# A gated ConvFFN's sigmoid: two ScalarE passes replaced by an addition and a power on GpSimd

**Profile.** One profiled execution on the slowest core, in us unless ns is written; L12 is line 12 of the kernel. 1 busy time (PEld: TensorE's weight loads), 2 busy tenths in 40 slices (PEclk: granted clock), 3 DMA queues, 4 the chain that ended last, 5 costly groups with the idle time before them and its releaser, 6 DMA issues.

```text
span 2371.7 us, 39245 instructions; the slowest of 8 cores (2359.6 to 2371.7 us)
## 1 busy us (share of the span) xinstructions
PE 1875.0 (79%) x10676; PEld 853.4 (36%) x10676; DVE 1357.2 (57%) x2885; ACT 1429.3 (60%) x2296; POOL 216.0 (9%) x224
## 2 busy tenths in 40 slices
PE   5998686788876787779878778887877888866795
PEld 2554344344333233333333333333333333323342
DVE  2332565465565445776767455564745555574686
ACT  1222343265665576687875768897677989834462
POOL 1000000000000000111110001111000111100131
PEclk9999787699897688899998899999889999988897
DMA  9898461011113463456354211212321121241342
GB/s 153 204 207 227 113 118 47 16 42 40 40 40 79 134 136 72 101 134 141 77 138 137 99 39 65 81 54 81 125 98 45 46 89 54 81 147 67 109 142 80
DMA packets 60816, 230.82 MB, mean 97 GB/s; under 512 B 7152, under 2 KB 25152, under 8 KB 43584
## 3 DMA queue, kind: packets, MB, share of 16 engines
q0 software_dynamic: 18704, 87.41, 18.6%
q1 hardware_dynamic: 37552, 138.79, 16.8%
q10 hardware_dynamic: 4352, 2.10, 0.3%
HBM read 223.79 MB, written 59.64 MB: 120 GB/s over the span
## 4 chain that ended last, share of the span: by engine, by line
PE 44%; DVE 16%; ACT 15%; issue 14%; DMA 8%; DVEq 1%; ACTq 1%; POOL 0%; SPq 0%; POOLq 0%
PE PS L893 9%; PE PS L504 7%; PE PS L991 5%; ACT ARENA L1176 5%; PE PS L885 4%; PE PS L852 3%; ACT ARENA L1172 3%; PE PS L836 3%; PE PS L856 3%; DMA xur<-ARENA 2%; PE PS L871 2%; DMA ARENA<-w_in 2%; ACT ARENA L1341 1%; DVE ARENA L1708 1%; ACT ARENA L1033 1%
## 5 line engine op out<-in xcount | busy, mean ns | idle before, releaser
L893 PE MATMUL PS<-ARENA 128*128 128x512 bf16 (+1 forms) x2080 | 438.5, 364 | 48.1 <-DVE ARENA L1778 29.4
L1172 ACT ACTIVATE ARENA<-PS 128x1024 f32<-128x1024 f32 (+4 forms) x333 | 299.8, 900 | 173.7 <-PE PS L839 102.2
L1270 ACT ACTIVATE ARENA<-PS 128x1024 bf16<-128x1024 f32 (+3 forms) x320 | 287.6, 899 | 69.2 <-PE PS L856 62.4
L1176 ACT ACTIVATE ARENA<-ARENA 128x1024 bf16<-128x1024 f32 (+4 forms) x333 | 310.8, 933 | 1.3
L504 PE MATMUL PS<-ARENA 128*128 128x512 bf16 (+1 forms) x1096 | 275.8, 408 | 29.0 <-DVE ARENA L1366 11.0
L893 PEld LDWEIGHTS PS<-ARENA 128*128 128x128 bf16 x2080 | 189.3, 102 | 270.3 <-issue 100.0
L1678 DVE TENSOR_TENSOR ARENA<-ARENA 128x1024 bf16<-128x1024 bf16 (+3 forms) x288 | 176.9, 614 | 121.4 <-ACT ARENA L1176 87.3
L836 PE MATMUL PS<-ARENA,KT 64*128 64x512 bf16 (+3 forms) x640 | 160.6, 370 | 63.1 <-ACT ARENA L1270 62.5
L991 PE MATMUL PS<-ARENA 128*128 128x512 bf16 (+1 forms) x748 | 182.0, 395 | 29.3 <-DVE ARENA L1814 29.3
L1331 ACT ACTIVATE ARENA<-PS,CONVP 128x512 f32<-128x512 f32 (+1 forms) x220 | 151.4, 699 | 87.3 <-PE PS L893 70.6
L1953 POOL TENSOR_TENSOR ARENA<-ARENA 128x512 f32<-128x512 f32 (+1 forms) x88 | 143.9, 1636 | 583.5 <-DVE ARENA L1803 583.4
(11 more groups left out here) (192 smaller groups left out, 2242.5 us busy)
## 6 DMA issues: line engine op xcount, KB each, us to landing
ARENA<-w_up SPq DMA_DIRECT2D x30, 1024.0 KB, 5.0
ARENA<-lnp POOLq DMA_DIRECT2D x24, 512.0 KB, 6.2
ARENA<-w_dn SPq DMA_DIRECT2D x12, 1024.0 KB, 4.9
ARENA<-w_up POOLq DMA_DIRECT2D x10, 1024.0 KB, 10.8
w_up<-ARENA SPq DMA_DIRECT2D x10, 1024.0 KB, 5.7
xur<-ARENA SPq DMA_DIRECT2D x8, 1024.0 KB, 18.3
ARENA<-xur SPq DMA_DIRECT2D x8, 1024.0 KB, 5.2
ARENA<-xo POOLq DMA_DIRECT2D x16, 512.0 KB, 7.3
```

The lines of the kernel that those rows point to most:

```text
L893: ins = pe.matmul(PS[:, b, 0:n], wslot(*wkey)[:, kc, fc * 128:(fc + 1) * 128], XT[:, kc, c0:c0 + n], start=kc == 0, stop=kc == 7)
L1172: act.activation(out=EXPZ_of(z, rows), in_=z, func=AF.Exp, scale=0.125).then_inc(*mark("expz", *key))
L1176: act.activation(out=sp, in_=EXPZ_of(z, rows), func=AF.Ln, bias=1.0, scale=1.0).then_inc(*mark("sp", *key))
L1270: act.activation(out=ATT[it["x"]][:, :, it["q0"]:512], in_=z_of(it), func=AF.Exp, scale=0.125).then_inc(*read_mark("z", *it["job"]))
```

**Starting point.**

- time, median of 2 runs: 2434.56 us (2381.62 and 2487.5)
- time of the profiled execution: 2373.2 us
- its span, slowest core: 2371.7 us
- TensorE busy: 1875.0 us (79%)
- ScalarE busy: 1429.3 us (60%)
- VectorE busy: 1357.2 us (57%)
- GpSimd busy: 216.0 us (9%)
- GpSimd's product L1953, 88 of them: 143.9 us

**Task.**

```python
def conv_ffn(x, conv_past, w_up, conv_w, conv_b, w_down):
    t = x.shape[1]
    u = x @ w_up
    u_pad = jnp.concatenate([conv_past.astype(u.dtype), u], axis=1)
    c = conv_b
    for j in range(CONV_W):
        c = c + conv_w[j] * u_pad[:, j:j + t]
    a, g = jnp.split(c, 2, axis=-1)
    return (jax.nn.silu(a) * g) @ w_down, u_pad[:, -(CONV_W - 1):]
```

**Change tried.** After the first exponential the logarithm and the second exponential on ScalarE are dropped. GpSimd, behind its product of a and g, waits for the exponential, adds 1 in place, and raises the result to the power of minus one, whose exponent is a constant column broadcast over the tile.

```diff
+    NEG1 = CF[:, 27:28]
...
                 act.activation(out=e, in_=CB[0][ch % 2][:, 0:n], func=AF.Exp, scale=-1.0).then_inc(*mark("ea", s, ch))
-                act.wait_ge(*after("ea", s, ch))
-                act.activation(out=e, in_=e, func=AF.Ln, bias=1.0, scale=1.0).then_inc(*mark("la", s, ch))
-                act.wait_ge(*after("la", s, ch))
-                act.activation(out=e, in_=e, func=AF.Exp, scale=-1.0).then_inc(*mark("sig", s, ch))
...
                 pool.tensor_tensor(out=g_, in0=a_, in1=g_, op=ALU.mult).then_inc(*mark("ag", s, ch))
+                pool.wait_ge(*after("ea", s, ch))
+                e = SA[ch % 2][:, 0:n]
+                pool.tensor_scalar(out=e, in0=e, scalar1=1.0, scalar2=None, op0=ALU.add).then_inc(*mark("la", s, ch))
+                pool.wait_ge(*after("la", s, ch))
+                pool.tensor_tensor(out=e, in0=e, in1=NEG1.to_broadcast([128, n]), op=ALU.pow).then_inc(*mark("sig", s, ch))
...
+    cf[:, 27] = -1.0
```

**Outcome.** The edit cost 317.9% of the run time.

| | before | after |
|---|---|---|
| time, median | 2434.56 us (2 runs, 2381.62 to 2487.5) | 9941.22 us (2 runs, 9928.84 to 9953.6) |
| span of the profiled execution | 2371.7 us | 9927.3 us |
| ScalarE busy | 1429.3 us | 1336.8 us |
| GpSimd busy | 216.0 us (9%) | 7760.3 us (78%) |

The change makes the kernel 4.18 times as long (ratio 4.1791, 95% interval 4.1481 to 4.2102). In some executions the cores of one die run at a lower clock and the time is longer, as in the run of 2487.5 us; every ratio here leaves such runs out.

What follows compares the result with a forecast made beforehand. VectorE was taken to pace the last stage and ScalarE the stages before. Losses of 154 us (last stage), 194 us (stages before) and 66 us (first attended stage) made +414 us on 2373 us: 2790 us, range 2390 to 3600.

Steps and rivals of the forecast that it cites:

- the price of the power: GpSimd's power in each gate: a logarithm, product and exponential by arithmetic, some six passes of 1.27 us, 7.6 us.
- How the extra time passes on: Of 8.6 us more per gate, the last stage hides some 1.6 us; the stages before pass on two thirds, 5.7 us.
- the prediction's own shares: Growth per gate: 7 us for 22 in the last stage, 4.4 for 44 before, 3 for 22 in the first attended stage.
- GpSimd and VectorE excluding each other: VectorE's small addition, its product into HT and the attention's product, with two SBUF operands, would wait behind GpSimd's power.
- ScalarE's relief: Two ScalarE passes of 0.63 us dropped per gate: at most 83 us in the first three stages, nothing in the last.
- The strongest rival: Power costs no more than the product, 1.27 us; 83 us gained outweigh some 30 lost: 2320 us; chance of faster 0.08.
- both passes lie on the path: GpSimd's addition and power both stand between the convolution and VectorE's product into HT, 8.6 us more per gate.
- what the last stage hides: In the last stage some 1.6 us of the 8.6 us added per gate can be hidden, leaving 22 x 7 = 154 us.
- who sets the pace in each stage: VectorE in the last stage's gate phase (busy 109.0 of 136 us), ScalarE in the stages before (165.17 of 190 us).
- The addition: GpSimd's added addition in each gate, between the convolution and VectorE's product into HT, taken for about 1 us.

**Why the prediction was wrong.**

The direction was right, the size was not: 2790 us forecast, with a range to 3600, and 9941.22 us measured.

**Main cause.** GpSimd's power takes 81.94 us on 128x512 float32 elements, 160 ns a column, 88 times, and everything of the gate waits for it: 7436.9 us of powers in a span that grew by 7555.6 us. With the power made a product of the same operands, and nothing else, the instruction took 1.04 us and the kernel 2528.72 us; with the power on half of the columns each took 41.15 us and the kernel 6253.68 us.

**The step that failed: the price of the power.** The prediction built it from six passes of GpSimd's product, 1.27 us each, 7.6 us, with room for a factor of three. It is 65 products (81.94 / 1.26), 10.8 times the estimate. Neither the count of six nor the pricing of a power in passes of a product came from a row. The Trainium skill, "GPSIMD Engine Reference", section 3.1, gives about 2.6 cycles for an element of a two-input operation; at its 1.2 GHz that makes, as an estimate, 1.11 us for 512 columns, and the product took 1.26 us here. At the same clock the power's 160 ns a column are 192 cycles, again an estimate. How those cycles are spent inside is left open. They did not depend on the data at hand: the 66 powers on 512 columns of each of the eight cores lie within 0.01 us of each other. The exponent was -1 in all of them.

**How the extra time passes on.** The prediction let the last stage hide 1.6 us of the added step and the stages with attention pass on two thirds of it. The first held: a gate of the last stage grew by 82.3 us, for 83.5 us of power and addition, so 1.2 us were hidden. The second failed: a gate of the third stage, which has attention, grew by 82.9 us for the same 83.5, and one of the first stage, with 576 columns, by 94.2 for 93.9. The buffers of the chunks are double, and the other engines had no work for so long: between two of its matmuls TensorE stood still for up to 84 us in the third stage. With the measured 83.5 us a gate the prediction's own shares give about 22 x 82 + 44 x 54 + 22 x 54 = 5370 us more, 2200 short. Nor do the shares hold for a short step. With a product in the power's place the two added passes are 2.5 us; against the kernel with ScalarE's two passes dropped and nothing in their place, a gate of the third stage took 2.8 us longer (at a mean granted clock of 0.91 and not 1.00), and one of the last stage 0.8 us.

**GpSimd and VectorE excluding each other.** The prediction had VectorE's two-operand operations wait behind the power for its whole length. This was wrong: VectorE's small addition that met a power was held until 1.06 us after the power's start at 512 columns and 0.64 us at 256, and one that started 1.1 to 1.3 us behind the start ran at its usual 0.17 us. Later in a full-tile power VectorE started none, so what it would meet there is not shown. With an unread power of 4.15 us added to each gate of the kernel before, VectorE's products on 512 columns inside it kept their 0.69 us and the kernel became 0.6% slower. The cause of the loss is VectorE's wait for the power's result (7573.1 us), not contention. The Trainium skill, "SBUF — State Buffer", section "SBUF: two separate sides", says that the shared pair of ports is held for the whole instruction. For GpSimd's product the trace agrees (VectorE's product started with it took 1.79 us and not 0.69); for the power the measurement differs, as VectorE got in after 1.06 of 81.94 us, and the measurement decides.

**ScalarE's relief.** The prediction put it at up to 83 us in the three stages that ScalarE paces and at nothing in the last. The mechanism was right and the size two thirds: with the two passes dropped and nothing put in their place the kernel took 2316.83 us and not 2372.55, 56 us less, and the last stage, which VectorE paces, kept its 21 gates' time (108.3 us and not 108.8).

**The strongest rival.** It said that at a product's price the kernel would take 2320 us. That was wrong too: with a product in the power's place it took 2528.72 us. The rival had the last stage lose 30 us and the three stages with attention gain 83. The last stage lost 17 us (125.6 and not 108.8 from its first product to its last), but the three others, measured so, lost 116 us in place of gaining. The rival charged GpSimd's passes there to GpSimd's idle time. But they stand in series between the exponential and VectorE's product: 1.50 us of addition and 1.04 us of product replace two ScalarE passes of 0.63 us, they queue behind GpSimd's other product, and the product in the power's place holds VectorE back (its small addition, met 0.13 us behind the start, ended 1.06 us after it). VectorE waited 217.4 us for GpSimd, against 99.2 us for ScalarE before, and ScalarE 127.5 us for VectorE, against 16.5. VectorE's product into HT also took 1.28 us in the mean on 512 columns, against 0.81. Taking all 93.8 us of the products in the power's place off the loss of 155 us would still leave a loss. That even a power for nothing would not pay in this order of work is argued from that; no run shows it.

**What held.** That both passes lie on the path, what the last stage hides, and who sets the pace in each stage. The addition was taken for 1 us and took 1.57, which is small beside the power. The range was the other fault: no row priced the one term that carried the sum, and a factor of three around a guess is not a bound.

**What to carry to other kernels.**

An operation that no row of the trace prices can't be bounded by counting passes of a simple one: measure it alone on one tile first, for here a power on GpSimd cost as much as 65 products. Work moved from a busy engine to an idle one is not free while it stays on the chain: with two buffers and the consumer waiting, two short GpSimd passes turned a relief worth 56 us into a loss of 155 us. Keep the power off GpSimd for wide tiles; at 160 ns a column it suits a handful of columns off the path at most.

**What the runs showed of the hardware that was not expected.**

GpSimd's power costs 160 ns a column of 128 float32 elements, and some 0.3 us besides: 4.15 us for 24, 41.15 for 256, 46.25 for 288, 81.94 for 512 and 92.22 for 576.

It holds back VectorE's two-operand operations at its beginning, for longer with more columns (until 1.06 us after its start for 512, 0.64 for 256), and lets one in after that; the 1.06 us are as long as GpSimd's product of 512 columns takes in all (1.04 us). That it fetches its operands in that time and then computes is a reading of these numbers, not shown.

GpSimd's addition of a constant, with one tile operand, took 1.50 us on 512 columns, longer than the product of a tile with a broadcast column (1.04 us) or with a second tile (1.26 us alone).
